# Square roots straight from the sums of squares, the first shift vector on VectorE, and loads that start behind x

## The chip, the cores and the metric

The kernel runs on one core of a Trainium2 chip. The metric is the device time of one execution in microseconds (us). The kernel before the change took 1148.26 us, the median of 3 runs (1147.45 to 1153.53).

## The reference, cut to what matters

Two blocks work on x of 512 tokens by 1024 channels, all in fp32. The change sits mostly in the first one:

```python
mods = silu(c) @ ada_w + ada_b                 # c: 1024, ada_w: 1024 x 6144
sh1, sc1, g1, sh2, sc2, g2 = split(mods, 6)    # six vectors of 1024
u = rms_norm(x, mix_pre_g) * (1 + sc1) + sh1
y = pool_mixer(u, pool_w, pool_scale)          # window means minus u, four 256 x 256 products
x = x + g1 * rms_norm(y, mix_post_g)
f = conv_ffn(rms_norm(x, ffn_pre_g) * (1 + sc2) + sh2, ...)   # 1024 -> 5632 -> 2816 -> 1024
x = x + g2 * rms_norm(f, ffn_post_g)
# second block: gated delta rule mixer, layer_norm, gated linear attention mixer, layer_norm
```

with `rms_norm(x, g) = x * rsqrt(mean(x * x) + eps) * g`. The later norms (of f, of the keys and queries, of the mixers' outputs, and both layer norms) take a root of a sum plus an epsilon in the same way.

## The kernel before, in words

The kernel is one program with its order written out by hand for each engine; semaphores tie the engines together. Tokens are four tiles of 128 (`tt`), channels eight blocks of 128 (`cb` or `k`). The big products run on TensorE (PE) with each operand split into a high and a low part (`wh`, `wl`, `xth`, `xtl`) and three matmuls per product (L291 to L293). ScalarE (ACT) writes the high part of each weight unit, GpSimd (POOL) the low part. SyncE (SP) loads the units of 1 MB into two slots `raw`.

The stage ahead of those products is where the change acts:

- The matrix `ada_w` comes in 24 loads of 1 MB, called units here: unit 4j+n holds a quarter n of the rows for the vector j (0 is sh1, 1 is sc1, 2 is g1, 3 is sh2, 4 is sc2, 5 is g2). Six slots `ada` hold them. SP issues unit u only when unit u-6 has been used (`ada_used`, L325), and it issues everything in one order: c, ident, x, a wait for all of x (L332), units 0 to 7, the two halves of `pool_w`, units 8 to 13, the first weight unit, units 14 to 19, a bias row, the second weight unit, units 20 to 23.
- For vectors 0 to 4, PE multiplies a unit with the silu of c (L1803), DVE copies the partial sums out (`ada_sum`, L1098 or L1094), and PE sums the parts and turns the vector into columns (`mod_col`, L1813) or a row (`mod_row`, L1822). Vector 5 is summed on DVE with one scalar_tensor_tensor per 128 rows (`gate_sum`, L1235).
- x is squared and summed on ACT (L501). DVE scales the sum and adds epsilon (L1044), ACT takes the root (L509), DVE the reciprocal (L1050), ACT scales x to `xn` (L567), and PE applies the window matrices to it in eight blocks (`pool_block`, L1839), which ACT copies out (L571). `band_sums` (L1085) are copies of the window matrices' column sums. Two rows, `pool_scale_row` (L1077) and `post1_row` (L1079), are spread over the partitions by PE (L1879).
- When sc1 is known, ACT scales the eight blocks (L575), and DVE adds sh1 times the band sums (L1149); DVE also multiplies `pool_w` by `pool_scale` in two halves (`scale_weights`, L1137). PE multiplies the result with `pool_w`, one token tile after another (`mixed`, L1854), with units of ada_w between the groups.
- Each tile of y is squared (ACT), scaled by its root and g1 and added to x (`add_mixed`, L1118 and L1120); x is squared again and scaled (`norm_scale`, L591), turned by PE (`turn_normed`, L1773), copied, modulated with sc2 and sh2 and split. Then the long product stage starts, at about 79 us.

At single places PE runs short matmuls of no use to the result (`keep_busy`, L1779).

Of the kernel before, what the change touches and what calls it, by code (L numbers as in the profile page):

```python
# [15 lines left out]
P = 128  # L16
T, D = 512, 1024
# [52 lines left out]
def build(nc, a, out, debug=None):  # L70
# [30 lines left out]
    glast_exp = at("glast_exp", CONST + 7584, [LH, TT])  # L101

# [21 lines left out]
    vec_rows = at("vec_rows", PH + 24 * KB, [D])  # L124
# [85 lines left out]
    with ExitStack() as ctx:  # L210
# [88 lines left out]
        def _(sp):  # L299
# [32 lines left out]
            sp.wait_ge(S("x_in"), 16 * TT)  # L332
# [77 lines left out]
        def _(pool):  # L410
# [8 lines left out]
            nc.gpsimd.memset(one_col[:, 32:33], 1.0).then_inc(S("prepared"), 1)  # L419

# [50 lines left out]
        def _(act):  # L471
# [31 lines left out]
            roots = [0]  # L503
# [60 lines left out]
            root(stat[:, 0, 0:TT])  # L564
# [7 lines left out]
            act.wait_ge(S("mods_done"), 2)  # L572
# [108 lines left out]
            for tt in range(TT):  # L681
                act.wait_ge(S("proj_mm"), tt + 1)
                square_sum(junk_f[:], bank2(2 * tt), stat[:, 3, tt:tt + 1])
                root(stat[:, 3, tt:tt + 1])
# [114 lines left out]
            root(scal[:, RKI, :, 0:4])  # L799
# [10 lines left out]
            root(scal[:, RKI, :, 4:8])  # L810
# [9 lines left out]
            root(scal[:, QS].rearrange("p t h -> p (t h)"))  # L820
# [73 lines left out]
            root(coef[:, 1].rearrange("p t h -> p (t h)"))  # L894
# [113 lines left out]
            def output_squares(tt):  # L1008
# [4 lines left out]
                root(stat[:, 4 + tt, 0:LH])  # L1013
# [15 lines left out]
        def _(v):  # L1029
# [1522 lines left out]
```

## Time and profile before

| what | value |
|---|---|
| median of the timed runs | 1148.26 us |
| span of the profiled execution, first to last instruction | 1146.0 us |
| PE busy | 1128.1 us (98%) |
| DVE, ACT, POOL busy | 551.4, 503.3, 450.0 us |
| HBM read and written | 122.77 and 5.26 MB |
| mean granted TensorE clock | 0.995 of full |

The profiled execution is shown by its span; what a timed run has around it is within the 2.26 us between the span and the median. PE is busy nearly everywhere, so what shortens or lengthens the time is what PE waits for, or what it runs at the lower clock, and both are found almost only in the first 80 us.

### The profile page before, as it was taken

What the parts mean: (1) busy time and instruction counts of PE and PEld (TensorE: products, weight loads), DVE (VectorE), ACT (ScalarE), POOL (GpSimd) and SP (SyncE); (2) the same over time, 40 slices, a digit from 0 to 9 for tenths busy, and PEclk for the clock granted to TensorE, in tenths of its full rate; (3) what the DMA queues carried; (4) which work ended last, traced back from release to release, by engine and by line L of the source; (5) the groups of instructions that cost most, each with busy time, mean ns of one, the idle gap of its engine ahead of it and who ended that gap; (6) DMA issues with size and microseconds to landing.
All of it is one profiled execution on the core that took longest, in us unless ns stands there. A gap on an engine that the chain in (4) does not pass through costs nothing.

```text
span 1146.0 us, 17133 instructions
## 1 busy us (share of the span) xinstructions
PE 1128.1 (98%) x6818; PEld 920.9 (80%) x6818; DVE 551.4 (48%) x907; ACT 503.3 (44%) x701; POOL 450.0 (39%) x340
## 2 busy tenths in 40 slices
PE   9999999999999999999999999999999999999997
PEld 6568888888888888878788878888888888888886
DVE  2472554334452234577986655422200443676836
ACT  4474553544421223865443245745322343534632
POOL 0015544445455471654442311034454534564430
PEclk9899999999999999999999999999999999999999
DMA  9994232332342333424232211222243322323201
GB/s 347 413 360 132 74 110 77 106 110 73 110 126 79 110 110 112 148 86 136 74 88 98 74 37 38 74 74 74 96 137 110 110 79 82 103 75 112 74 1 74
DMA packets 86216, 128.97 MB, mean 113 GB/s; under 512 B 13300, under 2 KB 66306, under 8 KB 85895
## 3 DMA queue, kind: packets, MB, share of 16 engines
q1 hardware_dynamic: 80706, 119.62, 30.9%
q10 hardware_dynamic: 5445, 8.42, 2.1%
q8 instruction: 48, 0.79, 0.3%
q14 instruction: 17, 0.14, 0.0%
HBM read 122.77 MB, written 5.26 MB: 112 GB/s over the span
## 4 chain that ended last, share of the span: by engine, by line
PE 88%; DVE 6%; ACT 3%; DMA 1%; issue 1%; SPq 0%; POOL 0%; DVEq 0%; ACTq 0%; POOLq 0%
PE ps L291 24%; PE ps L293 23%; PE ps L292 23%; PE ps L1773 3%; DVE conv_v L1291 2%; PE ps L1854 1%; PE ps L1803 1%; PE ps L2244 1%; DVE diag L1352 1%; PE ps L2245 1%; PE ps L1779 1%; PE ps L2313 1%; PE ps L2303 1%; PE ps L2250 1%; DVE outer L1349 1%
## 5 line engine op out<-in xcount | busy, mean ns | idle before, releaser
L426 POOL TENSOR_TENSOR wl<-raw,wh 128x512 fp32r<-128x512 f32 x312 | 419.4, 1376 | 615.6 <-ACT wh L477 615.6
L291 PE MATMUL ps<-xth,wh 128*128 128x512 f32 (+1 forms) x832 | 324.6, 390 | 1.5 <-DVE xtl L1188 0.9
L293 PE MATMUL ps<-xth,wl 128*128 128x512 f32 (+1 forms) x832 | 317.5, 382 | 0.0
L292 PE MATMUL ps<-xtl,wh 128*128 128x512 f32 (+1 forms) x832 | 317.2, 381 | 0.0
L477 ACT ACTIVATE wh<-raw 128x2048 fp32r<-128x2048 f32 x78 | 149.3, 1914 | 303.9 <-PE ps L293 281.9
L291 PEld LDWEIGHTS ps<-xth,wh 128*128 128x128 f32 x832 | 156.5, 188 | 34.7 <-issue 4.4
L293 PEld LDWEIGHTS ps<-xth,wl 128*128 128x128 f32 x832 | 156.4, 188 | 30.4
L292 PEld LDWEIGHTS ps<-xtl,wh 128*128 128x128 f32 x832 | 156.7, 188 | 28.8 <-issue 0.5
L1196 DVE SCALAR_TENSOR_TENSOR conv_out<-ps,conv_taps,conv_out 128x511 f32<-128x511 f32 x44 | 32.8, 744 | 124.8 <-ACT conv_out L644 124.8
L1291 DVE SCALAR_TENSOR_TENSOR conv_v<-ps,gdn_taps,conv_v 128x511 f32<-128x511 f32 (+2 forms) x96 | 71.8, 748 | 38.2 <-ACT conv_v L712 35.5
L291 PE MATMUL ps<-wh,xth 128*128 128x512 f32 x176 | 69.7, 396 | 0.1
L293 PE MATMUL ps<-wh,xtl 128*128 128x512 f32 x176 | 68.5, 389 | 0.0
L292 PE MATMUL ps<-wl,xth 128*128 128x512 f32 x176 | 68.5, 389 | 0.0
L291 PE MATMUL ps<-wh,act_parts_h 128*128 128x512 f32 x160 | 62.4, 390 | 0.0
L293 PE MATMUL ps<-wh,act_parts_l 128*128 128x512 f32 x160 | 62.3, 389 | 0.0
L292 PE MATMUL ps<-wl,act_parts_h 128*128 128x512 f32 x160 | 62.2, 389 | 0.0
L1610 DVE SCALAR_TENSOR_TENSOR xres<-xres,ps 128x1024 f32<-128x1024 f32 x7 | 8.5, 1220 | 90.5 <-PE ps L293 90.5
L712 ACT ACTIVATE conv_v<-ps,gdn_taps 128x512 f32<-128x512 f32 x32 | 21.9, 683 | 54.7 <-PE ps L293 29.9
L291 PE MATMUL ps<-wh,ogt_h 128*128 128x512 f32 x112 | 43.8, 391 | 0.0
L293 PE MATMUL ps<-wh,ogt_l 128*128 128x512 f32 x112 | 43.6, 389 | 0.0
L292 PE MATMUL ps<-wl,ogt_h 128*128 128x512 f32 x112 | 43.6, 389 | 0.0
L1222 DVE CAST act_parts_h<-acts 128x512 fp32r<-128x512 f32 x20 | 9.9, 495 | 65.3 <-PE ps L293 65.3
(350 smaller groups left out, 1644.9 us busy)
## 6 DMA issues: line engine op xcount, KB each, us to landing
ada<-in_ada_w SPq DMA_DIRECT2D x24, 1024.0 KB, 11.3
raw<-in_gdn_w_in SPq DMA_DIRECT2D x24, 1024.0 KB, 5.2
raw<-in_ffn_w_up SPq DMA_DIRECT2D x22, 1024.0 KB, 4.9
raw<-in_gla_w_in SPq DMA_DIRECT2D x12, 1024.0 KB, 5.0
raw<-in_ffn_w_down SPq DMA_DIRECT2D x11, 1024.0 KB, 4.9
raw<-in_gdn_w_out SPq DMA_DIRECT2D x8, 1024.0 KB, 4.9
raw<-in_gla_w_out SPq DMA_DIRECT2D x4, 1024.0 KB, 5.0
xres<-in_x SPq DMA_DIRECT2D x4, 512.0 KB, 4.9
```

What stands on the lines that cost most here:

```text
L291: nc.tensor.matmul(o, lh, rh, start=first, stop=False)
L292: nc.tensor.matmul(o, lh, rl, start=False, stop=False)
L293: return nc.tensor.matmul(o, ll, rh, start=False, stop=last)
L426: rest = nc.gpsimd.tensor_tensor(lo[:, part], raw[:, s, part], hi[:, part].bitcast(f32), ALU.subtract)
L477: nc.scalar.activation(wh[:, s if w is None else w, :], raw[:, s, :], ACT.Copy).then_inc(hi_done, 1)
L712: nc.scalar.activation(conv_v[:, sub, :], ps[:, piece_bank(piece), :], ACT.Copy, scale=gdn_taps[:, 3, ch:ch + 1]).then_inc(S("tap3"), 1)
L1196: V.scalar_tensor_tensor(dst[:, 1:T], src[:, 0:T - 1], conv_taps[:, 0, ds(chunk, 1)], dst[:, 1:T], ALU.mult, ALU.add).then_inc(S("conv_lef ...
L1291: V.scalar_tensor_tensor(dst[:, j:T], src[:, 0:T - j], gdn_taps[:, 3 - j, ch:ch + 1], dst[:, j:T], ALU.mult, ALU.add)\
L1349: V.tensor_tensor(prod, diag[:, 0:j, j:j + 1].broadcast_to([P, j, n]), diag[:, j:j + 1, j + 1:32].broadcast_to([P, j, n]), ALU.mult).then_ ...
L1352: V.tensor_tensor(diag[:, 0:j, j + 1:32], diag[:, 0:j, j + 1:32], prod, ALU.add).then_inc(S("diag_done"), 1)
L1773: return X.transpose(o, x, ident[0:n, 0:n])
L1779: X.matmul(ps[:, b, 0:256], ones[:, 0:1].broadcast_to([P, P]), group_rows[:, 0:1].broadcast_to([P, 256]), start=True, stop=True)
```

## The change

It has four parts.

1. Roots. The instruction of DVE that scales a sum and adds epsilon goes, for every norm. ACT takes the root with the scale in its instruction and epsilon from a new column `eps_cols`, and waits for its own sum of squares. For the keys and queries it waits for the sum of DVE or PE, and reads the queries' sums from PSUM.
2. The first vector, sh1, is summed on DVE from units 0 to 3 (`shift_sum`, eight instructions over 128x1024) and turned into columns by eight matmuls (`shift_col`). Its four units on PE go.
3. Loads. SP no longer waits for x. Units 6 to 9 wait for the sums of sh1 (two sums each), the later ones for PE as before. The first weight unit is issued ahead of units 12 and 13.
4. Order. The rows' turning uses bank 0, the two row vectors are spread and copied later, the silu of c is taken between the second and third square of x, `scale_weights(0)` stands ahead of the sum of sc1, and units 12 and 13 (of sh2) stand between the products of y. Two pairs of `keep_busy` stand around the columns of sc1 and sh1.

```diff
-                if u >= ADA_SLOTS:
-                    sp.wait_ge(S("ada_used"), u - ADA_SLOTS + 1)
+                if u >= ADA_SLOTS + 4:
+                    sp.wait_ge(S("ada_used"), u - ADA_SLOTS - 3)
+                elif u >= ADA_SLOTS:
+                    sp.wait_ge(S("shift_summed"), 2 * (u - ADA_SLOTS) + 2)
...
-            sp.wait_ge(S("x_in"), 16 * TT)
             for u in range(8):
                 ada_unit(u)
...
-            for u in range(8, 14):
+            for u in range(8, 12):
                 ada_unit(u)
             unit(0, (0, w_up[0, 0]))
-            for u in range(14, 20):
+            for u in range(12, 20):
                 ada_unit(u)
...
-            def root(x):
-
-                roots[0] += 1
-                act.wait_ge(S("mean_done"), roots[0])
-                nc.scalar.activation(x, x, ACT.Sqrt).then_inc(S("root_done"), 1)
+            def root(x, total, eps=0):
+
+                act.wait_ge(S("squares_summed"), sums[0])
+                nc.scalar.activation(x, x, ACT.Sqrt, scale=1.0 / total, bias=eps_cols[:, eps:eps + 1]).then_inc(S("root_done"), 1)
...
-            act.wait_ge(S("rows_turned"), 1)
-            nc.scalar.activation(c_col[:], ps[:, 6, 0:KD], ACT.Silu).then_inc(S("c_silu"), 1)
             for tt in range(TT):
                 act.wait_ge(S("x_in"), 16 * TT)
+                if tt == TT // 2:
+                    act.wait_ge(S("rows_turned"), 1)
+                    nc.scalar.activation(c_col[:], ps[:, 0, 0:KD], ACT.Silu).then_inc(S("c_silu"), 1)
                 square_sum(junk[:], xres[:, tt, :], stat[:, 0, tt:tt + 1])
...
-            act.wait_ge(S("mods_done"), 2)
+            act.wait_ge(S("mods_done"), 1)
...
-            def inv_root(x, total, eps, count):
-
-                v.wait_ge(S("squares_summed"), count)
-                V.tensor_scalar(x, x, 1.0 / total, eps, ALU.mult, ALU.add).then_inc(S("mean_done"), 1)
-                inverse(x)
...
+            def shift_sum(k):
+
+                u = k // 2
+                v.wait_ge(S("c_silu"), 1)
+                if k % 2 == 0:
+                    v.wait_ge(ada_full[u], 16)
+                if k == 0:
+                    V.tensor_scalar(shift_acc[:], ada[:, u, 0, :], c_col[:, 0:1], None, ALU.mult).then_inc(S("shift_summed"), 1)
+                else:
+                    v.wait_ge(S("shift_summed"), k)
+                    V.scalar_tensor_tensor(shift_acc[:], ada[:, u, k % 2, :], c_col[:, k:k + 1], shift_acc[:], ALU.mult, ALU.add)\
+                        .then_inc(S("shift_summed"), 1)
...
+            for k in range(KD):
+                shift_sum(k)
+            scale_weights(0)
             ada_sum(1)
             mod_col(1, 3, SC1, PRE1)
+            mod_col(0, 2, SH1)
...
-            for cb in range(4, KD):
-                pool_block(cb)
-            mod_col(0, 2, 0)
-            mod_col(0, 2, 1)
             for n in range(4):
                 ada_unit(1, n)
+            pe.wait_ge(S("pooled_done"), KD)
+            keep_busy(2, 7)
             mod_col(1, 3, 0)
             mod_col(1, 3, 1)
+            shift_col(2)
+            keep_busy(2, 7)
             ada_unit(2, 0)
...
             mixed(0, gate_unit)
             mixed(1, gate_row)
-            mixed(2)
+            ada_unit(3, 0)
+            mixed(2, second_shift)
             mixed(3)
-            for n in range(4):
-                ada_unit(3, n)
+            ada_unit(3, 2)
+            ada_unit(3, 3)
```

How the instructions move is shown at three places. First DVE, from the last copy of the rows to the first multiplication of `pool_w`, before (`ada_part` are the partial sums of a vector, `mod_cols` the finished columns, `post_row` is `post1_row`):

```order
L1074 COPY cond_cols<-ps 128x48 [waits rows_turned]
L1077 COPY pool_scale_row<-ps 128x1024 [waits vec_mm,cols_done]
L1079 COPY post_row<-ps 128x1024 [waits vec_mm]
L1044 TENSOR_SCALAR stat<-stat 128x4 [waits squares_summed]
L1050 RECIPROCAL stat<-stat 128x4 [waits root_done]
L1085 COPY band_sum<-ps 128x512 [waits pool_mm,inverse_done]
L1085 COPY band_sum<-ps 128x512 [waits pool_mm] x3
L1098 COPY ada_part<-ps 128x512 [waits ada_used]
L1105 TENSOR_TENSOR mod_cols<-ps,cond_cols 128x8 [waits mod_mm]
L1098 COPY ada_part<-ps 128x512 [waits ada_used]
L1107 SCALAR_TENSOR_TENSOR mod_cols<-ps,cond_cols 128x8 [waits mod_mm]
L1109 TENSOR_TENSOR mod_cols<-mod_cols,cond_cols 128x8 [waits cols_done]
```

The same stretch of DVE in the changed kernel, from the reciprocal on:

```order
L1054 RECIPROCAL stat<-stat 128x4 [waits root_done,cols_done]
L1102 COPY band_sum<-ps 128x512 [waits pool_mm,inverse_done]
...
L1081 COPY pool_scale_row<-ps 128x1024 [waits vec_mm]
L1083 COPY post_row<-ps 128x1024 [waits vec_mm]
L1092 TENSOR_SCALAR shift_acc<-ada,c_col 128x1024 [waits ada_full0,c_silu]
L1095 SCALAR_TENSOR_TENSOR shift_acc<-ada,c_col,shift_acc 128x1024 [waits shift_summed,c_silu]
...
L1150 TENSOR_TENSOR pool_w<-pool_w,pool_scale_row 128x1024 [waits vec_done,pool_in]
L1115 COPY ada_part<-ps 128x512 [waits ada_used]
L1124 SCALAR_TENSOR_TENSOR mod_cols<-ps,cond_cols 128x8 [waits mod_mm]
L1126 TENSOR_TENSOR mod_cols<-mod_cols,cond_cols 128x8 [waits cols_done]
L1122 TENSOR_TENSOR mod_cols<-ps,cond_cols 128x8 [waits mod_mm]
```

The two row copies moved behind the reciprocal and the band sums, eight sums of sh1 follow them, and the multiplication of `pool_w` now stands ahead of the copy of sc1's partial sums.

Second ACT, from its first load of a function table to the root, before:

```order
L560 ACT_TABLE_LOAD
L560 ACTIVATE c_col<-ps 128x8 [waits rows_turned]
L501 ACTIVATE junk,stat<-xres 128x1024 [waits x_in]
L501 ACTIVATE junk,stat<-xres 128x1024 [waits squares_summed,x_in] x3
L509 ACT_TABLE_LOAD
L509 ACTIVATE stat<-stat 128x4 [waits mean_done]
```

and in the changed kernel:

```order
L506 ACT_TABLE_LOAD
L506 ACTIVATE junk,stat<-xres 128x1024 [waits x_in]
L506 ACTIVATE junk,stat<-xres 128x1024 [waits squares_summed,x_in]
L570 ACT_TABLE_LOAD [waits rows_turned]
L570 ACTIVATE c_col<-ps 128x8 [waits x_in]
L506 ACTIVATE junk,stat<-xres 128x1024 [waits squares_summed]
L506 ACTIVATE junk,stat<-xres 128x1024 [waits squares_summed,x_in]
L511 ACT_TABLE_LOAD [waits squares_summed]
L511 ACTIVATE stat<-stat,eps_cols 128x4 [waits prepared]
```

Two squares moved ahead of the silu, and there is one more table load.

Third PE, from the columns of sc1 to the first products of y, in the changed kernel (before, L1813, L1803 and L1854 follow each other here without the rows of L1781 and L1897):

```order
L1804 MATMUL ps<-ada,c_col 32x512 [waits ada_full1]
L1804 MATMUL ps<-ada,c_col 32x512 x3
L1781 MATMUL ps<-group_rows,ones 128x256 [waits pooled_done]
L1781 MATMUL ps<-group_rows,ones 128x256
L1814 MATMUL ps<-group_rows,ada_part 32x1 [waits ada_summed]
...
L1897 MATMUL ps<-ones,shift_acc 128x1 [waits shift_summed]
L1897 MATMUL ps<-ones,shift_acc 128x1 x7
L1781 MATMUL ps<-group_rows,ones 128x256 x2
L1804 MATMUL ps<-ada,c_col 32x512 [waits ada_full2]
```

The eight matmuls of `shift_col` and two pairs of short ones came in here, and the columns of sh1 (32 small matmuls) went from a place further ahead.

## Rows read from the trace of the kernel before

**Rows 1.** The page: span, and busy time of PE.

```profile
span 1146.0 us, 17133 instructions
...
PE 1128.1 (98%) x6818; PEld 920.9 (80%) x6818; DVE 551.4 (48%) x907; ACT 503.3 (44%) x701; POOL 450.0 (39%) x340
```

**Rows 2.** Busy time by stretch: start:end, then PE, PEld, DVE, ACT, POOL, PEclk, DMA share, GB/s.

```profile
10.00:11.00 1.00, 1.00 (x6) 0.89 (x5) 0.39 (x2) 0.00 (x0) 0.00 (x0) 1.00 0.60 91
22.40:26.50 4.10, 4.10 (x36) 3.94 (x40) 0.00 (x0) 2.46 (x4) 0.00 (x0) 1.00 1.02 414
36.50:38.60 2.10, 0.71 (x64) 0.63 (x64) 1.20 (x4) 0.18 (x1) 0.00 (x0) 0.99 1.00 404
38.60:44.90 6.30, 5.72 (x20) 2.83 (x24) 6.30 (x9) 4.83 (x8) 0.00 (x0) 0.50 1.03 421
```

**Rows 3.** Timeline of the start: start us, duration us, engine, line, operation.

```profile
9.33 13.49 SPq L326 DMA_DIRECT2D ada<-in_ada_w  x8
...
12.10 0.18 ACT L560 ACTIVATE c_col<-ps 128x8 f32<-128x8 f32 x1 [4.11 <-PE ps L1773]
...
15.22 1.21 DVE L1079 COPY post_row<-ps 128x1024 f32<-128x1024 f32 x1
...
17.06 1.28 ACT L509 ACT_TABLE_LOAD   x1
...
18.35 0.21 ACT L509 ACTIVATE stat<-stat 128x4 f32<-128x4 f32 x1
...
18.80 2.48 DVE L1085 COPY band_sum<-ps 128x512 f32<-128x512 f32 x4
18.80 4.27 ACT L567 ACTIVATE xn<-xres,stat 128x1024 f32<-128x1024 f32 x4 [0.24 <-DVE stat L1050]
```

**Rows 4.** DMA issues at 9.4, 21.6 and 23.4 us: count, KB, us to landing.

```profile
ada<-in_ada_w SPq DMA_DIRECT2D x1, 1024.0 KB, 5.1
...
ada<-in_ada_w SPq DMA_DIRECT2D x1, 1024.0 KB, 9.0
...
pool_w<-in_pool_w SPq DMA_DIRECT2D x1, 512.0 KB, 12.4
```

**Rows 5.** Timeline of DVE, lines L1179 and L1235.

```profile
79.45 0.54 DVE L1179 TENSOR_SCALAR pooled<-pooled,mod_cols 128x512 f32<-128x512 f32 x1
...
132.80 5.24 DVE L1235 SCALAR_TENSOR_TENSOR g_acc<-ada,c_col,g_acc 128x1024 f32<-128x1024 f32 x4
```

**Rows 6.** Timeline from 32 to 50 us.

```profile
32.83 3.62 PE L1803 MATMUL ps<-ada,c_col 128*32 128x512 f32 x30
...
36.49 0.69 DVE L1098 COPY ada_part<-ps 128x512 f32<-128x512 f32 x1 [3.27 <-PE ps L1803]
...
37.23 0.71 PE L1813 MATMUL ps<-group_rows,ada_part 128*32 128x1 f32 x64 [0.79 <-DVE ada_part L1098]
...
38.41 1.22 DVE L1137 TENSOR_TENSOR pool_w<-pool_w,pool_scale_row 128x1024 f32<-128x1024 f32 x1
38.41 5.01 ACT L575 ACTIVATE pooled<-pooled,mod_cols 128x512 f32<-128x512 f32 x8 [5.44 <-DVE mod_cols L1109]
...
39.56 2.74 DVE L1149 SCALAR_TENSOR_TENSOR pooled<-band_sum,mod_cols,pooled 128x512 f32<-128x512 f32 x4
...
49.27 1.02 ACT L501 ACTIVATE junk<-ps 128x1024 f32<-128x1024 f32 x1 [5.85 <-PE ps L1854]
```

**Rows 7.** Timeline from 52 to 76 us.

```profile
52.87 9.66 PE L1854 MATMUL ps<-pool_w,pooled 128*128 128x256 f32 x44
...
63.82 0.20 ACT L509 ACTIVATE stat<-stat 128x1 f32<-128x1 f32 x1 [0.80 <-DVE stat L1044]
...
66.47 0.58 ACT L611 ACTIVATE ada_part<-ps 128x512 f32<-128x512 f32 x1
...
74.42 1.09 PE L1773 MATMUL ps<-ident,xn 128*128 128x128 f32 x8
```

**Rows 8.** Timeline of the last layer norm.

```profile
1141.69 0.20 ACT L509 ACTIVATE mv<-mv 128x1 f32<-128x1 f32 x1 [0.22 <-DVE mv L1636]
```

More of the change, by code:

```diff
@@ L527, in layer_norm_sums @@
                     square_sum_about(tt)
-                    root(mv[:, tt, 1:2])
+                    root(mv[:, tt, 1:2], D, 1)
                     if split and tt >= 1:
@@ L583, in norm_root @@
             def norm_root(what, tt):
-                root(stat[:, 1 if what == "y" else 2, tt:tt + 1])
+                root(stat[:, 1 if what == "y" else 2, tt:tt + 1], D)
             def norm_scale(tt):
@@ L683, in _ @@
                 square_sum(junk_f[:], bank2(2 * tt), stat[:, 3, tt:tt + 1])
[L684 removed]
+                root(stat[:, 3, tt:tt + 1], D)
                 if tt >= 1:
@@ L798, in _ @@
             silu(2, 1)
-            root(scal[:, RKI, :, 0:4])
+            root_of("sums_ready", 4, scal[:, RKI, :, 0:4], scal[:, RKI, :, 0:4])
             conv_first(3, 0)
@@ L809, in _ @@
             square(4)
-            root(scal[:, RKI, :, 4:8])
+            root_of("sums_ready", 8, scal[:, RKI, :, 4:8], scal[:, RKI, :, 4:8])
             for n in range(5, 8):
@@ L1588, in _ @@
             v.wait_ge(S("squares_summed"), 4 * TT + TT * H)
-            step(V.tensor_tensor(coef[:, 1], coef[:, 0], scal[:, QA], ALU.mult))
-            V.tensor_scalar(coef[:, 1], coef[:, 1], EPS, None, ALU.add).then_inc(S("mean_done"), 1)
+            V.tensor_tensor(coef[:, 1], coef[:, 0], scal[:, QA], ALU.mult).then_inc(S("sums_ready"), 1)
             roots[0] += 1
@@ L1874, in turn_normed @@
                 turn_tile(xn[:, tt, :], turned_bank(tt))
-            pe.wait_ge(S("prepared"), 8)
-            for r, b in ((0, 2), (32, 0)):
-                for half in range(2):
-                    mm = X.matmul(ps[:, b + half, :], ones[r:r + 1, 0:1].broadcast_to([1, P]), vec_rows[r:r + 1, half * 512:half * 512 + 512],
-                                  start=True, stop=True)
-                mm.then_inc(S("vec_mm"), 1)
-            pe.wait_ge(S("c_silu"), 1)
-            pe.wait_ge(S("cols_done"), 4)
-            keep_busy(2, 4)
             pe.wait_ge(S("band_in"), 20)
@@ L1891, in _, with shift_col @@
                 mm.then_inc(S("pool_mm"), 1)
-            pe.wait_ge(S("vec_done"), 2)
-            ada_unit(0, 0)
-            ada_unit(0, 1)
-            pe.wait_ge(S("cols_done"), 8)
-            for cb in range(4):
-                pool_block(cb)
-            ada_unit(0, 2)
-            ada_unit(0, 3)
-            for cb in range(4, KD):
-                pool_block(cb)
-            mod_col(0, 2, 0)
-            mod_col(0, 2, 1)
+            for r, b in ((0, 2), (32, 0)):
+                if r:
+                    pe.wait_ge(S("c_silu"), 1)
+                    pe.wait_ge(S("cols_done"), 4)
+                for half in range(2):
+                    mm = X.matmul(ps[:, b + half, :], ones[r:r + 1, 0:1].broadcast_to([1, P]), vec_rows[r:r + 1, half * 512:half * 512 + 512],
+                                  start=True, stop=True)
+                mm.then_inc(S("vec_mm"), 1)
+            def shift_col(b):
+                pe.wait_ge(S("shift_summed"), KD)
+                for k in range(KD):
+                    mm = X.matmul(ps[:, b, k:k + 1], shift_acc[:, k * P:(k + 1) * P], ones[:, 0:1], start=True, stop=True)
+                mm.then_inc(S("mod_mm"), 1)
+            pe.wait_ge(S("cols_done"), 8)
+            for cb in range(KD):
+                pool_block(cb)
+            pe.wait_ge(S("vec_done"), 2)
             for n in range(4):
                 ada_unit(1, n)
+            pe.wait_ge(S("pooled_done"), KD)
+            keep_busy(2, 7)
             mod_col(1, 3, 0)
             mod_col(1, 3, 1)
+            shift_col(2)
+            keep_busy(2, 7)
             ada_unit(2, 0)
-            pe.wait_ge(S("pooled_done"), KD)
             def gate_unit(g):
```

117 lines of the change are left out of this document (56 added, 61 removed).

## The prediction

> **What bounds the kernel.** I read the page first: PE is busy for 1128.1 of 1146.0 us [rows 1]. So only about 18 us are free of PE work, and an edit beside PE's stream gives nothing. I then listed what PE waited for, and read the stretches with PE's granted clock. Nearly all the lost time lies ahead of the long products: PE stands for 1.4 of the 2.1 us from 36.5 to 38.6, and the stretch from 38.6 to 44.9 has a granted clock of 0.50, the lower level of 1.2 GHz [rows 2]. The timeline of the start shows why PE has to wait there: the loads of ada_w start at 9.33 when x is in [rows 3], the first lands 5.1 us later, and unit 6, issued at 21.59, needs 9.0, so that it lands at 30.6 behind its forerunners [rows 4]. From 10 to 11 us the queues move only 91 GB/s, and 414 from 22.4 to 26.5, as in the later stretches [rows 2]: once started, the stream is bound by bandwidth, 1 MB in about 2.5 us. The second half of pool_w, issued at 23.4, lands at 35.8 [rows 4], 5.2 us and 2 MB behind unit 6, so unit 7 lies between them at about 33.1.
>
> **The first root.** Before, the four squares of x follow the silu of 12.10 and end at the table load of 17.06 (1.22 each), the load takes 1.28, the root 0.21, and xn starts at 18.80 [rows 3]. After, x is in at 9.33, two squares end at 11.8, the silu waits for the turned rows (12.10 [rows 3]), takes a table load more (1.28) and 0.18, so 13.6; two squares to 16.05, load to 17.35, root 17.6, reciprocal, xn at 17.8. The gain is 1.0 us: 2.8 earlier, minus 0.3 of waiting, 1.3 for the load and 0.2 for the silu. The DVE instruction that goes was hidden behind the load.
>
> The row shows root after load without a gap (17.06 + 1.28 = 18.34, root at 18.35 [rows 3]). The Trainium skill, ScalarE: Activation LUTs, section What ACT_TABLE_LOAD costs, puts a switch of tables at 1283 ns for the load plus 1380 ns of draining. By it the added load would cost 2.66 us, the start of xn would come at 19.2 and be no gain; the trace agrees with the load's 1.28 and shows no drain after it, so the sum goes without.
>
> **The loads.** Without the wait, ada_w follows x directly. The stream starts about 2 us earlier: it loses the gap at 10 to 11 us, but shares with what ACT's queue has left. Units 0 to 5 are in by about 26, and then the stream stops, since unit 6 waits for DVE. DVE does the band sums from 17.8 (2.48 [rows 3]), the two row copies (1.21 each), and stands at 22.7 before the first sum. That one, a tensor_scalar of 128x1024, has no row of its size; the nearest is 0.54 for 128x512, and 1.31 is the sum beside it [rows 5]. I take 1.08, twice 0.54; half and all of it matter little, 0.54 or 1.31 would move the later steps by -0.5 or +0.2. The others take 1.31 (5.24 for four [rows 5]). So two sums are done at 25.1, four at 27.7, all at 32.9. Unit 6 is issued at 25.1 and lands 5.1 later at 30.2; unit 7, issued at 27.7, at 32.8; pool_w behind it at 35.4. Before, these were at 30.6, 33.1 and 35.8. Of 2 us of lead 0.4 are left.
>
> **Scale and shift.** DVE now multiplies pool_w ahead of sc1: 35.5 + 1.22 = 36.7; the copy of the partial sums 0.7, PE's columns 0.75, two small steps 0.4 [rows 6]: sc1 at 38.6, before 38.4. ACT starts its eight blocks 0.2 later. PE's part of it, units 4 to 7, is not late: its eight blocks start when the band sums are copied at 20.3; four took 4.1 at full clock [rows 2], so they end at 28.5, or at 36.7 if all of them ran at half clock, since PE stands some 2 us before them. The low stretch seen before lasted 6.3 us [rows 2], which puts their end at 31.7 and, with 0.9 a unit (3.62 for four [rows 6]), the end of unit 7 at 35.3, against 36.7 for DVE. For sh1, shift_col adds 8 matmuls behind sc1's columns: 0.7 us (the 64 small ones took 0.71 [rows 6]) to 2 at half clock. Then DVE's eight additions and the second half of pool_w (8 x 0.69 + 1.22 = 6.7) start at 39.5 to 41.1 and end at 46.2 to 47.8. Before, they started at 39.56 [rows 6] behind the first half of pool_w, and so ended at about 46.2. What the first half of pool_w gives by standing earlier goes to shift_col.
>
> **The products of y.** Before, PE ran unit 8 and the first two groups at half clock and ended the first tile of y at 49.2, as ACT takes it at 49.27 [rows 6]. After, PE has the columns, shift_col and two keep_busy at its back, busy from 37.4 on, and at full clock each group and each unit takes about 1 us: the last group starts at 47.0 to 47.9 and ends at 48.1 to 48.9. If the clock is low as long as before, the end is 49.2. I take 48.1, a gain of 1.1.
>
> **To the long products.** Units 12 and 13 now stand ahead of and inside the third tile. Its end moves from 58.9 to 59.8 (+1.9 for the units, -1.1 from above; 0.216 a matmul pass [rows 7]). ACT, which squares tile after tile, starts that one 0.7 later, but no longer waits for DVE's small step between a square and its root. The longest such wait was 0.80, and the copy of sh2's parts behind it started at 66.47 [rows 7]; with two more of about half that length gone it starts at 66.1 to 66.7. PE needs that copy, and behind it runs units 16 to 19 and the last turns without a pause, where before it also waited 0.4 for units 18 and 19, which now are issued 5 us earlier. I put PE's last turn at 73.6 instead of 74.42 [rows 7], in line with the earlier end of the copy. The term is -0.8; its bounds are +0.8 (1.9 for the units less 1.1) and -1.9.
>
> **The rest.** Some 28 more small DVE steps go, nearly all beside PE work. The last layer norm is behind PE's last matmul: ACT's root starts at 1141.69, after 0.22 of waiting for DVE [rows 8], and without the step it follows the accumulator read directly. That is -0.2. The same chain stands at four other places (f, the keys, both attention outputs); PE is busy there [rows 1], and I take nothing, with -0.8 as the other end, 0.2 each. The scalars added to the root's instruction are bound by 0 and 0.1, and I take 0.
>
> **Sum.** -0.8 - 0.2 = -1.0 us on a span of 1146.0 [rows 1], so a span of 1145.0. The median lies 2.26 above the span, and I let that stand: 1148.26 - 1.0 = 1147.3.
>
> **Rivals.**
> - Slower: DVE holds the loads. Unit 6, unit 7, pool_w, then pool_w's multiplication and with it sc1 hang on one DVE chain, which hangs on the first root. Each us by which the second sum comes after 25.1 moves sc1 by one. For it: five links in a row, and no slack at the end, since sc1 is already 0.2 late. Against: every link is from a row. At 2 us late with PE at half clock over its first groups, y's first tile ends at 50.8, 1.6 later than before, the two units in the third tile cost 0.6 that ACT does not win back, and the last norm gives 0.2: +2.0, 1150.3. It decides from 27 us on.
> - Faster: the lead stays. If PE keeps its full clock and the two units in the third tile cost ACT nothing, the last turn comes 1.9 earlier, with 0.2 at the end and up to 0.8 in the middle: 1145.4. For it: the stream is saturated up to 44.9 and beyond [rows 2], and 2 us of it are won. Against: the gap between units 5 and 6.
> - Nothing: PE stands from about 34.5 to 37.4, longer than the 1.4 us that preceded the low clock before [rows 2]. The columns, shift_col and unit 8 run at 1.2 GHz, the shift comes at 41.1, y ends at 49; 0.2 is won there, units 12 and 13 eat it, and the last norm gives 0.2: 1148.1.
> - The first root not earlier. If a switch of tables takes longer than the load (its other end is twice 1.28), the root comes 1.3 later and all of DVE's chain with it: the first rival at 1.3 us, 2.0 x 1.3 / 2, so 1149.6. The rule of the Trainium skill above would do this.
>
> **How the numbers follow.** Forecast 0.36, nothing 0.24, faster 0.17, slower 0.2, the later root 0.03. The range is 1144.7 to 1150.6: it holds all five with half a us of spread between medians, and leaves out their far ends. About 5.7 us (0.5%) is what a measurement of this kernel can tell from no change. No case reaches it: even the whole stretch of low clock and waiting from 36.5 to 44.9 holds only 4.6 us of loss (1.4 and half of 6.3). So same has 0.94; faster gets 0.03 and slower 0.03.
>
> **What would show it.** In the changed profile: xn at 17.8 rather than 18.80; a gap of 1.5 to 2.5 us in the moved bytes around 25 us; unit 6 issued at 25.1; pool_w landed near 35.4, and DVE waiting for it; ACT's eight scalings from 38.6; the first square of y near 48.2; the last turn near 73.7; the root of the last norm right behind its accumulator read. The forecast is wrong if the first square of y starts after 50 or before 46.5, if the second sum is done after 27 us, or if rows of PE behind 100 us show a clock or a wait that the kernel before has not.

## The result, and the profile after

Measured: 1154.47 us, median of 14 runs, against 1147.81 of the kernel before in the same session. The ratio is 1.0055 with a 95% interval of 1.0047 to 1.0063: slower by 6.7 us between the medians, where I forecast 1147.3 and put the upper end of my range at 1150.6. The profiled execution has a span of 1152.9, 6.9 above that of before [rows 1].

First, where the time went. What PE waited for in the changed kernel, its longest waits (us in total, times, longest):

```profile
PE ps L1814 <- DVE ada_part L1115: 2.8, 1, 2.8
PE ps L1881 <- DVE edge_band L1069: 2.5, 1, 2.5
...
PE ps L1775 <- DMA vec_rows<-in_mix_post_g: 2.4, 1, 2.4
PE ps L1804 <- DMA ada<-in_ada_w: 1.6, 1, 1.6
```

All four lie ahead of 43 us. (The one left out between them, 2.5 us for GpSimd's `group_rows`, stands in before too.) The timeline of the changed kernel tells their order, and what came of them (start us, duration us, engine, line, operation, wait ahead of it):

```profile
13.69 0.68 PE L1775 MATMUL ps<-ident,rows 62*128 62x62 f32 x4 [2.44 <-DMA vec_rows<-in_mix_post_g]
...
14.45 1.28 ACT L570 ACT_TABLE_LOAD   x1 [2.48 <-PE ps L1775]
...
15.88 0.43 DVE L1066 COPY edge_band<-pool_band 128x512 f32<-128x512 f32 x1 [15.88 <-DMA pool_band<-in_pool_band]
...
16.86 0.82 PE L1881 MATMUL ps<-edge_band,ones 128*128 128x136 f32 x2 [2.50 <-DVE edge_band L1069]
...
24.94 1.23 DVE L1081 COPY pool_scale_row<-ps 128x1024 f32<-128x1024 f32 x1 [1.22 <-PE ps L1889]
...
27.21 0.74 DVE L1092 TENSOR_SCALAR shift_acc<-ada,c_col 128x1024 f32<-128x1024 f32 x1
...
28.07 9.70 DVE L1095 SCALAR_TENSOR_TENSOR shift_acc<-ada,c_col,shift_acc 128x1024 f32<-128x1024 f32 x7
...
32.60 0.47 SPq L338 DMA_DIRECT2D pool_w<-in_pool_w  x1
...
40.42 1.23 DVE L1150 TENSOR_TENSOR pool_w<-pool_w,pool_scale_row 128x1024 f32<-128x1024 f32 x1 [2.66 <-DMA pool_w<-in_pool_w]
...
43.27 3.57 PE L1897 MATMUL ps<-ones,shift_acc 128*128 128x1 f32 x16
...
43.81 5.01 ACT L584 ACTIVATE pooled<-pooled,mod_cols 128x512 f32<-128x512 f32 x8 [10.43 <-DVE mod_cols L1126]
...
57.29 1.02 ACT L506 ACTIVATE junk<-ps 128x1024 f32<-128x1024 f32 x1 [8.48 <-PE ps L1855]
...
85.98 0.81 ACT L633 ACTIVATE pooled<-pooled,mod_cols 128x512 f32<-128x512 f32 x1 [1.96 <-DVE pooled L1142]
```

Read it against before: the silu stood at 12.10 and xn at 18.80 [rows 3]; ACT's eight scalings at 38.41 and its first square of y at 49.27 [rows 6] are now at 43.81 and 57.29, 5.4 and 8.0 us late. The last row is ACT's first scaling of the pooled u; before it began here:

```profile
76.87 0.81 ACT L624 ACTIVATE pooled<-pooled,mod_cols 128x512 f32<-128x512 f32 x1 [1.96 <-DVE pooled L1125]
```

I use this instruction as a mark in all kernels. Ahead of it the changed kernel is 9.1 us late. Behind it the changed kernel runs 1152.9 - 85.98 = 1066.9 us, and before ran 1146.0 - 76.87 = 1069.1: 2.2 us are won back.

The first root of the late start is one load. Both kernels issue pool_band on ACT's queue at 5.6 to 5.7 us. KB and us to landing, from the DMA issues of 3.4 to 6.2 us, before:

```profile
pool_band<-in_pool_band ACTq DMA_DIRECT2D x1, 320.0 KB, 4.9
```

and in the changed kernel, where five units of ada_w stand behind x on SP's queue:

```profile
ada<-in_ada_w SPq DMA_DIRECT2D x5, 1024.0 KB, 14.0
...
pool_band<-in_pool_band ACTq DMA_DIRECT2D x1, 320.0 KB, 10.2
```

There was no room for more bytes in that time. From 4 to 10 us the kernel before already kept the DMA engines busy (start:end, PE, PEld, DVE, ACT, POOL, granted clock, DMA share, GB/s); the changed kernel moves 401 GB/s there:

```profile
4.00:10.00 6.00, 6.00 (x21) 4.91 (x20) 0.00 (x0) 1.28 (x1) 0.00 (x0) 1.00 1.00 392
```

The stretches of the changed kernel (PE, PEld, DVE, ACT, POOL, granted clock, DMA share, GB/s) show two consequences further on:

```profile
25.00:32.00 7.00, 7.00 (x60) 7.00 (x61) 6.65 (x6) 3.76 (x7) 0.00 (x0) 1.00 0.21 57
39.50:42.30 2.80, 0.01 (x1) 0.00 (x0) 1.82 (x2) 0.00 (x0) 0.00 (x0) 0.87 1.04 425
43.30:50.50 7.20, 7.20 (x32) 4.75 (x28) 3.92 (x8) 5.01 (x8) 0.00 (x0) 0.50 1.03 411
```

The stream of loads stops for about 7 us (57 GB/s) because unit 6 waits for DVE's second sum, and after PE has stood idle for 2.8 us its clock is at the lower level (0.50, 1.2 GHz) for the 7.2 us that follow.

### The profile page after: what moved, and what is told of

It is laid out like the page before. It is cut to its first block, busy times and chain, and to the rows that moved or that the text cites. A ratio compares the mean times of both kernels' runs of the same rounds, so it can differ in the third digit from the quotient of the medians.

```text
span 1152.9 us, 16971 instructions
## 1 busy us (share of the span) xinstructions
PE 1128.9 (98%) x6742; PEld 923.4 (80%) x6742; DVE 552.0 (48%) x885; ACT 507.1 (44%) x702; POOL 450.2 (39%) x342
## 4 chain that ended last, share of the span: by engine, by line
PE 85%; issue 5%; POOL 4%; ACT 2%; DVE 2%; DMA 2%; ACTq 0%; SPq 0%; DVEq 0%; POOLq 0%
PE ps L293 23%; PE ps L295 23%; PE ps L294 23%; POOL wl L431 3%; PE ps L1775 3%; PE ps L1855 1%; PE ps L2253 1%; PE ps L2254 1%; PE ps L1804 1%; DMA pool_band<-in_pool_band 1%; PE ps L2322 1%; POOL attn L455 1%; PE ps L2312 1%; PE ps L2259 1%; PE ps L2439 1%
## 5 line engine op out<-in xcount | busy, mean ns | idle before, releaser
L293 PE MATMUL ps<-wh,ogt_h 128*128 128x512 f32 x112 | 43.8, 391 | 0.0
## 6 DMA issues: line engine op xcount, KB each, us to landing
ada<-in_ada_w SPq DMA_DIRECT2D x24, 1024.0 KB, 10.2
```

The costliest lines, as they stand in the source:

```text
L293: nc.tensor.matmul(o, lh, rh, start=first, stop=False)
```

## The experiments

Fourteen kernels, each timed beside the kernel before (medians of that between 1147.29 and 1147.62). A kernel's executions differ by 1 to 6 us in their span, and the profiled one is a sample: the medians say what an edit is worth, the traces where it acts. The medians of two edited kernels are themselves uncertain by some 1 us against each other, so a difference of that size isn't settled by them. First the medians together, with two times read from each trace. "Mark" is ACT's first scaling of the pooled u, "behind" is the span less the mark.

| kernel | median | ratio to before, 95% | first square of y | mark | behind |
|---|---|---|---|---|---|
| before | 1147.8 | | 49.3 | 76.9 | 1069.1 |
| changed | 1154.5 | 1.0047 to 1.0063 | 57.3 | 86.0 | 1066.9 |
| e1_roots_only | 1145.1 | 0.9972 to 0.9991 | 48.0 | 75.9 | 1067.2 |
| e2_after_x_wait | 1151.7 | 1.0021 to 1.0049 | 54.2 | 82.9 | 1067.0 |
| e3_before_no_x_wait | 1152.3 | 1.0031 to 1.0059 | 54.1 | 81.6 | 1069.0 |
| e4_pool_w_ahead | 1150.3 | 1.0018 to 1.0040 | 51.8 | 80.5 | 1067.0 |
| e5_both | 1147.8 | 0.9997 to 1.0015 | 52.3 | 81.0 | 1066.9 |
| e6_both_units_back | 1146.5 | 0.9982 to 1.0000 | 52.3 | 79.5 | 1066.8 |
| e7_after_busy | 1155.2 | 1.0056 to 1.0084 | 56.0 | 84.7 | 1068.8 |
| e8_band_on_sp | 1149.1 | 1.0006 to 1.0025 | 51.1 | 79.8 | 1067.1 |
| e9_roots_key_step | 1147.3 | 0.9990 to 1.0008 | 48.6 | 76.1 | 1069.4 |
| e10_roots_early_loads | 1148.9 | 1.0005 to 1.0023 | 52.8 | 80.4 | 1066.1 |
| e11_roots_one_unit | 1149.3 | 0.9999 to 1.0021 | 52.7 | 80.2 | 1066.2 |
| e12_shift_mended | 1145.4 | 0.9968 to 0.9987 | 49.8 | 77.0 | 1066.9 |
| e13_mended_busy | 1145.8 | 0.9979 to 0.9997 | 50.0 | 77.2 | 1066.9 |
| e14_after_busy_start | 1153.1 | 1.0035 to 1.0062 | 55.2 | 83.9 | 1068.8 |

### The roots alone

The kernel before with `root(x, total)` and `root_of(...)` as in the change, the small steps of DVE gone, and nothing else.

> The kernel before with the roots taken from the sums alone; loads, first shift vector and order of the modulation as before. In the changed kernel PE's last turn is 9.1 us late (83.5 for 74.4) but the end only 6.9. Theory R (the roots give back 2 us, in the middle and at the end): this kernel is 1.5 to 2.5 us faster than before, about 1145.8, and the 1.8 us stall of PE near 510 us (on DVE's negation) is gone. Rival E (the start's delay is simply absorbed by slack behind it, the roots give only the 0.2 of the last norm): 1147.6, within 0.4 of before, and the stall near 510 stays.

Measured 1145.05, 2.5 below before. Behind the mark it has 1067.2, close to the changed kernel (1066.9), and e3, with the old roots, has 1069.0: the roots give 1.9 us there. So theory R holds (PE's stall near 510 us is gone as well), and the start alone costs the changed kernel about 9 us. Ahead of the mark e1 is 1.0 earlier, but its rows also happened to be turned 0.8 earlier (10.58 for 11.38), so this microsecond isn't settled.

Which root gives it? One DVE step of before and what stood beside it (timeline of before, 491 to 509 us):

```profile
491.55 5.02 POOL L426 TENSOR_TENSOR wl<-raw,wh 128x512 fp32r<-128x512 f32 x4
...
492.82 3.79 DVE L1312 TENSOR_SCALAR scal<-scal 128x16 f32<-128x16 f32 x1
...
496.64 0.21 ACT L509 ACTIVATE scal<-scal 128x16 f32<-128x16 f32 x1 [3.87 <-DVE scal L1312]
...
500.61 2.16 DVE L1338 SCALAR_TENSOR_TENSOR neg<-ps,scal,attn 128x128 f32<-128x128 f32 x8
...
508.53 1.13 PE L2136 MATMUL ps<-qkt 128*128 128x128 f32 x8 [1.81 <-DVE neg L1338]
```

A step on 16 numbers a partition takes 3.79 us. Its second instance takes 0.20:

```profile
520.61 0.20 DVE L1312 TENSOR_SCALAR scal<-scal 128x16 f32<-128x16 f32 x1
```

The long one ends at 496.61, 0.04 after GpSimd's four subtractions (491.55 + 5.02). I put this one step back into e1, where ACT's root of the first half of the keys' sums waits for it again:

```
             key_diagonal(3)
+            key_sums(0)
```

> e1_roots_only with one of the some 28 small steps put back: DVE adds eps to the first half of the keys' sums ahead of ACT's root. In the trace of before this 128x16 step takes 3.79 us at 492.8, ending with GpSimd's four 128x512 subtractions of 491.6 to 496.6, while its second instance at 520.6 takes 0.20; PE then waits 1.8 us for DVE's negation at 508.5. Theory P (the step is held up beside GpSimd's work, and that stall of PE is the whole of what the roots give behind 77 us): the step takes 3 to 4 us again, PE waits 1.5 to 2 us near 507, time 1.6 to 2.1 us above e1 (1146.9). Rival (the gain is spread over many of the steps): within 0.6 us of e1.

Measured 1147.26, 2.2 above e1 and not to be told from before (1147.62). In its trace the step is held up again and PE waits as before:

```profile
492.18 3.79 DVE L1315 TENSOR_SCALAR scal<-scal 128x16 f32<-128x16 f32 x1
...
507.89 1.13 PE L2127 MATMUL ps<-qkt 128*128 128x128 f32 x8 [1.81 <-DVE neg L1334]
```

So of some 28 steps this single one carries all but a few tenths of the gain. The Trainium skill, SBUF — State Buffer, section SBUF: two separate sides, says that VectorE and GpSimd share one pair of SBUF ports, held as an exclusive lock for a whole instruction by whichever starts first, where VectorE runs in a mode that uses two ports, or has two SBUF inputs beside a GpSimd operation that reads SBUF. The rows above agree in part (3.79 for 0.20, ending with GpSimd's work). But the step was held through three of GpSimd's instructions of 1.26 us (492.8 to 496.6) and not through one, the traces don't show in which mode VectorE ran it, and GpSimd's work was not taken away to try: that the lock is the cause is argued, not shown.

### The loads behind x

Put back into the changed kernel, one line:

```
+            sp.wait_ge(S("x_in"), 16 * TT)
             for u in range(8):
                 ada_unit(u)
```

> The changed kernel with one line put back: the loads of ada_w wait again until x has landed. Theory T1 (the loads of ada_w, issued right behind x, starve the small loads on ACT's queue): pool_band lands near 10.6 and not 15.9, the turned rows are ready near 12 and not 14.5, xn starts at 17.8 to 18.3 (20.2), the second shift sum is done near 26 (29.5), the first square of y comes 2 to 3 us earlier than 57.3, and the time falls by 2 to 3 us to about 1151.7. Rival T2 (the chain of eight sums on DVE, on which units 6 to 9 and pool_w wait, is what is slow): the start is freed, but the units come as late or later, the first square of y stays within 1 us of 57.3, time within 1 us of 1154.5. Rival T3 (cold PE): as T2, with the clock low from 38 to 50.

and taken out of the kernel before, the same line:

> The kernel before with one line taken out: the loads of ada_w don't wait for x. T1: pool_band lands 5 us later (near 15.9), the turned rows 2.4 us later, and as the silu stands ahead of all four squares here xn starts near 21 (18.8); the first square of y near 50 to 52 (49.3), time up by 1 to 2.5 us. Rival (the lead of the loads wins, as I had reckoned): pool_band within 1 us of 10.6, loads 2 us earlier, first square of y at 47.5 to 49.3, time 0 to 1.5 us less.

Measured 1151.65 (2.8 below the changed kernel) and 1152.34 (4.8 above before; I had said 1 to 2.5). Timeline of e3, and behind it of e2:

```profile
12.94 0.93 PE L1772 MATMUL ps<-ident,rows 62*128 62x62 f32 x4 [2.19 <-DMA vec_rows<-in_mix_post_g]
...
15.14 0.43 DVE L1061 COPY edge_band<-pool_band 128x512 f32<-128x512 f32 x1 [15.14 <-DMA pool_band<-in_pool_band]
```

```profile
10.98 0.43 DVE L1067 COPY edge_band<-pool_band 128x512 f32<-128x512 f32 x1 [10.98 <-DMA pool_band<-in_pool_band]
...
23.07 0.74 DVE L1093 TENSOR_SCALAR shift_acc<-ada,c_col 128x1024 f32<-128x1024 f32 x1
...
38.46 1.22 DVE L1151 TENSOR_TENSOR pool_w<-pool_w,pool_scale_row 128x1024 f32<-128x1024 f32 x1 [4.84 <-DMA pool_w<-in_pool_w]
```

Without the wait pool_band was in at 15.14 in e3, for 10.61 before; with it, at 10.98 in e2. This is the theory T1 from both sides. e3 also says that the line alone costs the kernel before 4.8 of the 6.7 us that the whole change costs. T1 is not all of it, though: in e2 DVE's first sum is 4.1 us earlier than in the changed kernel and the second is done at 25.3, as I had forecast, yet the time falls by 2.8 only. DVE now waits 4.84 us for pool_w, which stands behind units that wait for DVE's sums, and PE again stands for 2.9 us and then runs at the lower clock (0.57 from 41 to 49 us).

Is it the queue, or is there too little bandwidth? In the changed kernel the load of pool_band alone is moved:

```
-            act.dma_start(pool_band..., a["pool_band"]).then_inc(S("band_in"), 16)
+            sp.dma_start(pool_band..., a["pool_band"]).then_inc(S("band_in"), 16)   # behind x, ahead of ada_w
```

> The changed kernel with the load of pool_band moved from ACT's queue to SP's, between x and ada_w; nothing waits more than in the changed kernel. T1 says that a transfer on ACT's queue starves beside the ada_w stream and one on SP's ahead of it doesn't: pool_band lands by 11 (15.9), PE's band sums start behind the turned rows at 14.4 to 15 and not at 16.9, DVE's sums start 2 us earlier (25.2 for 27.2), and the time falls by 1.5 to 2.5 us; the turned rows stay late (13.7) and with them the root (19.6) and xn. Rival: total bandwidth alone is short, so it lands no earlier than 14 and the time is the changed kernel's within 0.7 us.

Measured 1149.13, 5.3 below the changed kernel and more than twice my figure. Timeline of this kernel:

```profile
10.39 0.43 DVE L1066 COPY edge_band<-pool_band 128x512 f32<-128x512 f32 x1 [10.39 <-DMA pool_band<-in_pool_band]
...
13.08 0.68 PE L1775 MATMUL ps<-ident,rows 62*128 62x62 f32 x4 [1.89 <-DMA vec_rows<-in_mix_post_g]
...
24.24 0.74 DVE L1092 TENSOR_SCALAR shift_acc<-ada,c_col 128x1024 f32<-128x1024 f32 x1
...
39.47 1.95 PE L1897 MATMUL ps<-ones,shift_acc 128*128 128x1 f32 x16
```

The band is 5.5 us earlier though nothing waits more and as many bytes are queued, so its place decides; the rows, left on ACT's queue, stay late (13.08). The first sum is 3.0 us earlier. What then holds DVE are these rows: the silu waits for them, the root for the silu, and DVE goes from its reciprocal (19.37) to the first sum without a pause. Where the loads wait for x the reciprocal comes at 17.48 and the first sum at 22.36 (e5, below). PE, which then stands 1.5 us ahead of sc1's columns and not 2.8, runs the shift's columns in 1.95 instead of 3.57. The Trainium skill, DMA: Bandwidth & Descriptors, section Queues, rings and completion order, says that each DMA engine takes turns between the queues that have work, a packet at a time. That would leave a small load its turn; the rows show it taking 10.2 us for 4.9, so by themselves they don't tell how the turns are shared.

Could the early stream be had without the harm? Both kernels start from e1 with pool_band on SP's queue behind x. e10 drops the wait for x and puts the silu between the second and third square; e11 issues one unit of ada_w ahead of the wait.

> e1_roots_only with pool_band on SP's queue between x and ada_w, no wait for x ahead of ada_w, and the silu between the second and third square. Units 6 and 7 still wait for PE's sums of the first shift vector, as before the change. If the loads bound the start of e1 (PE waits 2.3 us for them, sc1 at 37.6) the 5 us earlier stream wins: sc1 at 33 to 36, time 1 to 3 us below e1 (1142 to 1144). Rival (T1: the small rows on ACT's queue, turned at 13.1 and not at 10.6, delay silu, root and xn by 1.5 to 2 us and PE's first sums with them, so units 6 and 7 are issued later than 20): time 1 to 3 us above e1.

> e1_roots_only with pool_band on SP's queue behind x, and unit 0 alone of ada_w issued ahead of the wait for x, so that the queue isn't empty when x lands. T1: the rows on ACT's queue share with 1 MB only and are turned by 11.5 (10.6), the stream is 1 to 2 us ahead, sc1 0.5 to 1.5 us earlier than 37.6, time 0.5 to 1.5 us below e1. Rival (even one unit starves them as eight do): turned at 13, xn 2 us late, time 0.5 to 2 us above e1.

Measured 1148.85 and 1149.33, 3.8 and 4.3 above e1: the rival in both, and more than it said (1 to 3, and 0.5 to 2). The rows' turning in e1, e10 and e11:

```profile
10.58 0.68 PE L1757 MATMUL ps<-ident,rows 62*128 62x62 f32 x4 [0.16 <-DMA vec_rows<-in_mix_post_g]
```

```profile
13.19 0.68 PE L1757 MATMUL ps<-ident,rows 62*128 62x62 f32 x4 [1.49 <-DMA vec_rows<-in_mix_post_g]
```

```profile
13.21 0.68 PE L1758 MATMUL ps<-ident,rows 62*128 62x62 f32 x4 [1.49 <-DMA vec_rows<-in_mix_post_g]
```

One megabyte ahead of the wait goes with the same delay as eight; xn came at 19.62 and 20.78, for 18.15. Both kernels also have pool_band on SP's queue, issued ahead of the last of these rows, and no kernel had that move with the wait for x kept. So how much of e11's delay is the one unit and how much the 320 KB is open.

### The place of pool_w and of units 12 and 13

In the changed kernel the two loads of pool_w go ahead of unit 6, then with the wait for x as well, then with units 12 and 13 back behind the fourth tile:

```
-            for u in range(8):
+            for u in range(6):
                 ada_unit(u)
             sp.dma_start(pool_w[:, 0:2], ...)
             sp.dma_start(pool_w[:, 2:4], ...)
+            for u in range(6, 8):
+                ada_unit(u)
```

> The changed kernel with the two loads of pool_w issued ahead of unit 6 of ada_w, so that they don't wait for DVE's sums (in the changed kernel they are issued behind unit 7, at 32.6, and land at 40.4). T1: the start is as late as in the changed kernel (xn 20.2), but DVE multiplies pool_w at 37.8 without a wait, sc1's sum starts at 39.1 in place of 41.6, and the first square of y comes 1.5 to 2.5 us earlier than 57.3: time down by 1.5 to 2.5. T2 in its strong form (everything is this queue behind DVE): first square of y at 53 or earlier, time down by 4 us or more. Rival T3 (the loss sits in PE's low clock behind 43): within 0.7 us of the changed kernel.

> The changed kernel with both edits of the two runs before: ada_w waits for x, and pool_w is issued ahead of unit 6. Alone they gave 2.8 and 4.1 us; the first square of y came at 54.2 and at 51.8 (57.3 in the changed kernel, 49.3 before). If they are two links of one chain (DVE's eight sums start 4 us earlier by the one, and pool_w no longer comes last by the other) they add: sums done at 33.6, pool_w multiplied at 34.9, unit 7 the last to land near 34, sc1 near 36.5, first square of y at 47.5 to 49.5, time 1144 to 1146.5. Rival: with DVE freed PE or the stream of loads is next (unit 7 lands after 36): first square of y at 50 to 52, time 1147.5 to 1149.

> As e5_both, with units 12 and 13 of ada_w back behind the fourth tile's products, as before the change. From the first square of y to ACT's first scaling of the pooled u it took 27.6 us before and 28.7 in the changed kernel, in each run of it. Theory T5 (the two units in the third tile cost 1.1 us there): that stretch falls back to 27.6 and the time is 0.8 to 1.3 us below e5_both. Rival (the missing small steps and the order of the loads are worth the same either way, or the 1.1 is the third root's place): within 0.4 us of e5_both.

Measured 1150.33, 1147.78 and 1146.46. The place of pool_w is worth 4.1, more than T1 gave it: time and first square of y (51.8) are where T2 in its strong form had put them. So both theories hold a part, early loads that delay the small ones and a queue that stands behind DVE's sums. Besides DVE's wait the edit takes away PE's 2.8 us of standing (0.17 in its trace) and with them most of the low clock (0.79 from 40 to 48 us). The wait for x adds 2.6 on top (2.8 alone), so the two edits add. But the time is the rival's, 1.3 to 3.8 above what I had expected: in e5 PE's last unit waits for its load and sc1 comes at 41.26, not 36.5. (Its profiled execution is 1.9 above the median of its spans, so its rows flatter the rival.) The units' place comes to 1.3 between the medians, little more than their spread, but the traces agree: from ACT's first square of y to the mark it takes 28.7 us in the changed kernel and in e5, 27.6 before, 27.2 in e6, as T5 says.

The place of pool_w and of the units as in e6, with pool_band on SP's queue in place of the wait for x:

> The changed kernel with three edits: pool_band on SP's queue behind x, pool_w ahead of unit 6, units 12 and 13 behind the fourth tile. Alone they gave 5.3, 4.1 and (on e5_both) 1.3 us. If DVE's eight sums, on which units 6 to 9 wait, are now the bound (they start at 24.2 and end at 34.8) the second and third edit give 2 us together: 1146.5 to 1147.5, still 1.5 us or more above e1, which keeps the first shift vector on PE. Rival (the sums on DVE cost nothing once the loads are right): 1145 or less, equal to e1.

Measured 1145.39, 9.1 below the changed kernel and 0.3 above e1. Its trace: sums from 24.89, scalings at 38.72, first square of y at 49.80. So with the loads in this order the whole change is level with the roots alone; in the order of e6, with the wait for x, 1.4 us remain above e1. That doesn't mean that the sums on DVE are worth nothing: e10 has the same early loads with this vector on PE, and takes 3.5 us more. The two differ in other things too (the place of pool_w and of the row vectors, the dummy matmuls), so the 3.5 isn't theirs alone; but moving the sum seems to pay for what the early loads cost.

### PE's clock

Twelve dummy matmuls for two ahead of sc1's columns; six more ahead of the turned rows and five behind them; and five more ahead of them in e12:

```
-            keep_busy(2, 7)        e7:  keep_busy(12, 7)
-            keep_busy(14, 2)       e14: keep_busy(20, 2), and keep_busy(5, 2) ahead of the band sums
-            keep_busy(14, 2)       e13: keep_busy(19, 2)
```

> The changed kernel with 10 more dummy matmuls ahead of sc1's columns (12 for 2), where PE stands idle for 2.8 us (39.5 to 42.3) before a stretch with a granted clock of 0.50. Theory T3 (that idle time costs the clock behind it): shift_col takes 2.0 us for 3.5, the clock from 43 to 48 is 0.9 or more, the first square of y comes 1.5 to 3 us earlier, the time falls by 1.5 to 2.5 us. Rival: PE's idle stretch is filled but DVE and the loads set the pace all the same; first square of y within 0.7 us of 57.3, time within 0.7 us.

> The changed kernel with dummy matmuls in the two waits of PE at the start: 6 more ahead of the turned rows, 5 between these and the band sums. In the changed kernel the band sums take from 16.9 to 22.9 with a granted clock of 0.86 over the first 25 us. Theory C (a part of the loss is the clock): band sums end by 21.3, DVE's eight sums start 1 to 1.6 us before 27.2, and the time falls by 1 to 2.5 us (more than the start's gain, since PE is nearer to its sums when the loads are). Rival (the loads alone set the pace): sums start within 0.4 us of 27.2, or they start earlier and the time is within 0.7 us of the changed kernel.

> e12_shift_mended with 5 more dummy matmuls ahead of the turned rows, where PE waits 2.8 us. Theory C: the band sums (14.1 to 20.6, most of them at the lower clock) end 1.5 to 2.5 us earlier, DVE's sums start near 23 (24.9), time 0.8 to 2 us below e12, 1143.5 to 1144.5, and so below e1. Rival (DVE's sums are early enough, the stream of loads sets unit 7): time within 0.5 us of e12.

Measured 1155.19, 1153.11 and 1145.77: +0.7, -1.4 and +0.4, so theory T3 failed in time, theory C held in e14 (barely clear of the spread), and its rival held in e13. In e7 the clock is 1.00 over the stretch that had 0.50, and the shift's columns take 1.95:

```profile
43.30:50.50 7.20, 7.11 (x104) 5.00 (x103) 3.59 (x8) 4.74 (x8) 0.00 (x0) 1.00 1.02 408
```

Yet the dummies push sc1 back by 2.0 and win 3.3 behind it; the mark is only 1.3 earlier. In e14 the clock of the first 25 us is 1.00 (0.86), the sums start 2.1 us earlier, and the mark is 2.1 earlier. In e13 PE ends the band sums 2.8 us earlier, but DVE's first sum moves only from 24.89 to 24.52, as DVE is held by its reciprocal (19.64) and not by PE. Both e7 and e14 lose about 2 us again behind the mark (1068.8), most of it in one wait of PE: 1.8 and 2.0 us, where the changed kernel has 0.54. Timeline of e14 (the profiled execution is the slowest of its five, 1.4 above their median):

```profile
549.73 5.36 POOL L431 TENSOR_TENSOR wl<-raw,wh 128x512 fp32r<-128x512 f32 x4 [9.52 <-ACT wh L482]
549.79 1.42 DVE L1360 TENSOR_TENSOR diag<-diag,outer 128x184 f32<-128x184 f32 x1
...
553.87 2.30 DVE L1310 SCALAR_TENSOR_TENSOR conv_v<-ps,gdn_taps,conv_v 128x511 f32<-128x511 f32 x3
...
556.32 0.47 PE L293 MATMUL ps<-xth,wh 128*128 128x512 f32 x1 [2.02 <-DVE conv_v L1310]
```

In the changed kernel DVE takes its taps (`conv_v`) ahead of GpSimd's four and PE waits only 0.54, for GpSimd:

```profile
551.20 2.31 DVE L1310 SCALAR_TENSOR_TENSOR conv_v<-ps,gdn_taps,conv_v 128x511 f32<-128x511 f32 x3
...
551.58 5.30 POOL L431 TENSOR_TENSOR wl<-raw,wh 128x512 fp32r<-128x512 f32 x4 [9.27 <-ACT wh L482]
```

A small shift in time decides whether three of DVE's operations on diag and outer (1.33 to 1.42 each in e14, 0.3 to 0.4 away from GpSimd's work) fall beside GpSimd's work and ahead of taps that PE needs. How this shift comes about wasn't tried.

## Why the prediction was wrong

Taken by its steps:

- **The loads** failed, and with it the rest. I wrote that the stream "shares with what ACT's queue has left" and gave that nothing. It delayed pool_band by 5.3 us and the turned rows by 2.3. I had read that only 91 GB/s moved from 10 to 11 us [rows 2] and took it for an empty stretch to be filled. The earlier stream pushes in at 4 to 10 us, where the engines already moved 392 GB/s; I never listed what was in flight there.
- **DVE's start** in the same step: I let DVE reach the first sum at 22.7 by adding its own instructions. But its row copies wait for PE's vector rows, which stand behind the band sums, which wait for pool_band: 24.94 for the first copy, 27.21 for the first sum. Where the loads wait for x the addition comes out (first sum at 22.36 in e5, 23.07 in e2): it assumed the very start that the early loads spoil. The second sum was done at 29.5 (25.1), pool_w landed at 40.4 (35.4). The gap in the stream was about 7 us and not 1.5 to 2.5.
- **The first root**: the silu waited for the rows, whose time I had taken from before (12.10 [rows 3]). xn came at 20.19 and not 17.8. The terms I summed held, one load of 1.28 more and no pause between load and root: in e5, where the rows are turned at 10.72, xn starts at 17.70.
- **Scale and shift**: shift_col was mis-sized. I priced it by the 64 small matmuls (0.71 [rows 6]) and gave 2 us at the low clock; its sixteen passes took 3.57 there and 1.95 at full clock.
- **The products of y**: 57.3 for 48.1. Of 9.2 us, 5.2 are sc1 (43.8 for 38.6); the other 4.0 are the low clock and the shift's columns.
- **To the long products**: My -0.8 held the 1.1 us won ahead of it, so for the stretch itself I had +0.3. It grew by 1.1 us (27.6 to 28.7, first square of y to the mark). e6 shows that the place of the units costs 1.3, and that ACT's missing waits do not pay for it.
- **The rest**: I took nothing but the 0.2 at the end. One step gave 1.8 us (PE's wait) to 2.2 (e9 against e1). Its 3.79 us stood in the trace, and so did PE's 1.81 behind it; I had grouped the steps by kind and let PE's busy share answer for all.
- **The rivals**: "DVE holds the loads" named the chain and its point of decision (27 us; it was 29.5), but priced it at +2.0 for 2 us. It was 4.4 us late. sc1 moved by 5.2, about one for one as the rival had it, but the mark by 9.1: the low clock, which the rival priced as in before, came with a longer wait ahead of it, and shift_col ran in it. This is no fixed rate: e8 won 5.3 us with sums 3.0 earlier, e2 only 2.8 with sums 4.1 earlier.
- **The chances**: I argued that no case reaches 0.5%, as only 4.6 us of loss lie in the stretch from 36.5 to 44.9. That bounds what can be won there, and says nothing of what can be lost. With 0.03 for slower I left out the very side on which the unpriced load lay.

Of the signs I named, the root right behind its read at the end was seen, DVE did wait for pool_w (2.66 us, though at 40.4), and two came true of those that would make the forecast wrong: the first square of y after 50 and the second sum after 27.

## What to carry to other kernels

A load made earlier is paid for by the loads that had the engines in that time: before a wait is taken from a queue, list what the other queues have in flight there and who waits for each, down to the smallest, and look whether the engines have room. An engine's own instructions do not give its time of arrival; follow each wait back once more. And when many small steps go, look each up at its own place: here one of 28, held up beside GpSimd, was worth the whole of what they gave, and the roots alone (1145.05) beat both kernels.

## What the runs showed of the hardware

- A 320 KB load on one queue took 10.2 us instead of 4.9 when megabytes were queued on another, and 6.8 on that other queue ahead of them. With that load and one megabyte on the other queue, small rows of 4 to 64 KB were as late as with eight (turned at 13.21 and 13.19, 10.58 without either).
- A 128x16 tensor_scalar on DVE took 3.79 us beside four subtractions of GpSimd, held until the last of them ended, and 0.20 alone; tensor_tensors of 128x184 to 128x198 took 1.33 to 1.42 beside them.
- A tensor_scalar of 128x1024 took 0.74 us, where 128x512 had taken 0.54 [rows 5]; the sum beside it took 1.39 a piece and not 1.31.
- The square root with scale and bias took 0.29 to 0.30 us and 0.21 without them [rows 3].
